# Chunked scan of a Mamba-2 layer: both parts of y on channel partitions, the first chunk's state product left out, accumulators swapped by group

### Which function is being tuned?

```python
def ssd_scan(x, dt, A, Bm, Cm, s0):            # G=4 groups, E=8 heads each, P=64 channels, N=128 states
    ...                                        # 8 chunks of Q=128 tokens; s0 is zero for the prompt
    a_cs = jnp.cumsum(dt * A, axis=2)
    xdt = x * dt[..., None]
    ...
    y_diag = jnp.einsum('bclsge,bcsgep->bclgep', cb[..., None] * decay, xdt)
    to_end = jnp.exp(a_cs[:, :, -1:] - a_cs)
    chunk_states = jnp.einsum('bcsgn,bcsgep->bcgepn', Bm, xdt * to_end[..., None])
    chunk_decay = jnp.exp(a_cs[:, :, -1])
    def step(s, inp):
        dec, st = inp
        return dec[..., None, None] * s + st, s
    s_fin, s_in = lax.scan(step, s0, ...)
    y_off = jnp.einsum('bclgn,bcgepn->bclgep', Cm, s_in) * jnp.exp(a_cs)[..., None]
    y = (y_diag + y_off).reshape((b, L) + x.shape[3:])
    return y, s_fin
...
    y = y + d_skip.astype(f32).reshape(G, E)[..., None] * xs
    yg = y.reshape(b, L, G, E * P) * jax.nn.silu(z.astype(f32)).reshape(b, L, G, E * P)
    yg = yg * lax.rsqrt(jnp.mean(yg * yg, axis=-1, keepdims=True) + EPS)
```

### What was edited?

The product with the entering state is taken as four matmuls per chunk with the state as weights, so that its result has channels on partitions like the other part; its scale, `exp(a_cs)` spread over partitions, is loaded by DMA and exponentiated by ScalarE (`e_load`, `e_exp`), VectorE multiplies and adds, and nothing is turned back. In the first chunk of a group, where the entering state is zero, this part is left out, and the state is copied instead of decayed and added. The scaling of x to `xde` goes from one VectorE instruction to eight on ScalarE. The chunk products alternate between the accumulators by group, the four z tiles are all projected in the other one, and the first z tile is projected partly ahead of the chunks (6 of 8 parts) and partly in them. Their `silu` comes after the chunks. Cut to its core:

```diff
-        dta = a("dta", [P, 9, G * E])
+        dta = Area(a.at)("dta", [P, 9, G * E])
+        eacs1 = a("eacs1", [P, XT, P])
         acs_p = a("acs_p", [P, TT, G * E])
-        acs_e = a("acs_e", [P, TT, G * E])
         toe = a("toe", [P, TT, G * E])
         cdec = a("cdec", [P, TT, G * E])
...
-        y_nat = a("y_nat", [P, 512])
+        eacs0_at = a.at
+        s_out = a("s_out", [P, 512])
+        eacs = [Area(eacs0_at)("eacs0", [P, XT, P]), eacs1]
         S = a("S", [P, 512])
-        s_out = y_nat
         st = a("st", [P, 2, XT, N])
...
             def ssm_group(g, last):
+                ca, za = g % 2, 1 - g % 2
+
                 def chunk_in(c):
                     m = TT * g + c
                     cs = slice(c * P, (c + 1) * P)
-                    if c == 1:
+                    if c:
                         pe.wait_ge(xde_ready, m)
-                    elif c:
-                        pe.wait_ge(y_back, m - 1)
                     for i in range(XT):
                         ins = pe.transpose(M0[:, i * P:(i + 1) * P], xb[:, i, cs], ident)
                     ins.then_inc(x_turned, 1)
...
                     pe.transpose(M1[:, P:2 * P], bc[:, 0, cs], ident).then_inc(cb_done, 1)
 
                 def chunk_off(c):
-                    if c:
-                        pe.wait_ge(ynat_ready, TT * g + c)
-                    pe.wait_ge(s_ready, 9 * g + c + 1)
-                    pe.matmul(acc[1][:, 1024:1536], bc[:, 1, c * P:(c + 1) * P], S[:, :], start=True, stop=True).then_inc(yoff_done, 1)
+                    pe.wait_ge(s_ready, TT * g + c)
+                    pe.wait_ge(yoff_scaled, (TT - 1) * g + c - 1)
+                    for i in range(XT):
+                        ins = pe.matmul(acc[ca][:, 1024 + i * P:1024 + (i + 1) * P], S[:, i * P:(i + 1) * P], bc[:, 1, c * P:(c + 1) * P],
+                                        start=True, stop=True)
+                    ins.then_inc(yoff_done, 1)
 
...
                     for e in range(E):
                         half = slice(64 * (e % 2), 64 * (e % 2) + 64)
-                        ins = pe.matmul(acc[1][half, e // 2 * P:(e // 2 + 1) * P], xdt[:, c % 2, e * 64:(e + 1) * 64], dec[m % 3][:, e, :],
+                        ins = pe.matmul(acc[ca][half, e // 2 * P:(e // 2 + 1) * P], xdt[:, c % 2, e * 64:(e + 1) * 64], dec[m % 3][:, e, :],
                                         start=e < 2, stop=e >= E - 2)
                     ins.then_inc(ydiag_done, 1)
                     pe.wait_ge(xde_ready, m + 1)
                     pe.wait_ge(bnat_ready, m + 1)
-                    pe.matmul(acc[1][:, 512:1024], b_nat[:, c % 2, :], xde[:, c % 2, :], start=True, stop=True).then_inc(s_done, 1)
-
-                def chunk_out(c):
-                    m = TT * g + c
-                    pe.wait_ge(ynat_ready, m + 1)
-                    if c < TT - 1:
-                        pe.wait_ge(xde_ready, m + 2)
-                    else:
-                        pe.wait_ge(y_back, m)
-                    for i in range(XT):
-                        ins = pe.transpose(M0[:, i * P:(i + 1) * P], y_nat[:, i * P:(i + 1) * P], ident)
-                    ins.then_inc(y_turned, 1)
-
-                if g:
-                    project(1)
-                else:
-                    project(0)
+                    pe.matmul(acc[ca][:, 512:1024], b_nat[:, c % 2, :], xde[:, c % 2, :], start=True, stop=True).then_inc(s_done, 1)
+
+                project(za if g else ca)
...
-                for a in (0, 1, 0, 1) if g else (1, 0, 1):
+                for a in (ca, za, ca) if g else (za, ca):
                     project(a)
 
+                fills = ((2, 2), (1, 2), (1, 2), (1, 2), (1, 2), (2, 2), (1, 2), (1, 2))
+                k = KT
+
+                def fill(n):
+                    nonlocal k, unit
+                    for _ in range(n):
+                        if k == KT:
+                            unit = take()
+                            begin(za)
+                            k = 0
+                        project_part(za, unit[0], unit[1], (k,))
+                        k += 1
+
+                unit = None
+                fill(6)
                 pe.wait_ge(conved, 6 * g + 6)
                 chunk_in(0)
-                all_moved(1)
-                fills = ((1, 1, 1), (1, 1, 1), (1, 1, 0), (1, 1, 1), (1, 1, 1), (1, 1, 0), (1, 2, 1), (1, 2, 1))
-                k = KT
-
-                def fill(n, k, unit):
-                    project_part(0, unit[0], unit[1], range(k, k + n))
-
-                for c in range(TT):
+                all_moved(ca)
+                fill(fills[0][0])
+                chunk_in(1)
+                chunk_diag(0)
+                fill(fills[0][1])
+                for c in range(1, TT):
                     chunk_off(c)
                     if c < TT - 1:
                         chunk_in(c + 1)
-                    if k == KT:
-                        unit = take()
-                        begin(0)
-                        k = 0
-                    f0, f1, f2 = fills[c]
-                    fill(f0, k, unit)
+                    fill(fills[c][0])
                     chunk_diag(c)
-                    fill(f1, k + f0, unit)
-                    chunk_out(c)
-                    fill(f2, k + f0 + f1, unit)
-                    k += f0 + f1 + f2
-
-                pe.wait_ge(s_ready, 9 * g + 9)
-                pe.wait_ge(y_back, 8 * g + 8)
+                    fill(fills[c][1])
+
+                pe.wait_ge(s_ready, 8 * g + 8)
+                pe.wait_ge(xde_ready, 8 * g + 8)
                 for i in range(XT):
                     ins = pe.transpose(M0[:, i * P:(i + 1) * P], S[:, i * P:(i + 1) * P], ident)
                 ins.then_inc(s_turned, 1)
                 pe.wait_ge(ydiag_added, 8 * g + 8)
+                pe.wait_ge(yoff_scaled, 7 * g + 7)
                 if not last:
-                    project(1)
+                    project(ca)
...
+            def e_load(g, c):
+                if c == 2:
+                    act.wait_ge(s_stored, 16 * g + 1)
+                elif c > 2:
+                    act.wait_ge(y_back, (TT - 1) * g + c - 2)
+                elif g:
+                    act.wait_ge(y_back, (TT - 1) * g)
+                for half in range(2):
+                    act.dma_start(eacs[c % 2][64 * half:64 * half + 64, :, :],
+                                  acs_rows[c, E * g + half:E * g + E:2, :].partition_broadcast(64)).then_inc(e_loaded, 16)
+
+            def e_exp(g, c):
+                act.wait_ge(e_loaded, 32 * ((TT - 1) * g + c))
+                act.activation(eacs[c % 2][:, :, :], eacs[c % 2][:, :, :], ACT.Exp).then_inc(e_ready, 1)
+
...
                 def chunk_parts(c):
+                    m = TT * g + c
                     b_natural(c)
-                    act.wait_ge(x_turned, TT * g + c + 1)
+                    if not c:
+                        act.wait_ge(bc_stored, 16 * (g + 1))
+                    elif c >= 2:
+                        act.wait_ge(s_done, m - 1)
+                    act.wait_ge(xdt_ready, m + 1)
+                    for e in range(E):
+                        h = E * g + e
+                        ins = act.activation(xde[:, c % 2, e * 64:(e + 1) * 64], M0[:, e * 64:(e + 1) * 64], ACT.Copy,
+                                             scale=toe[:, c, h:h + 1])
+                    ins.then_inc(xde_ready, 1)
+                    act.wait_ge(x_turned, m + 1)
                     for i in range(XT):
                         own = xb[:, i, c * P:(c + 1) * P]
                         ins = act.activation(own, own, ACT.Copy, scale=dsk[:, XT * g + i:XT * g + i + 1])
...
-                z_in(0, 1, ACT.Silu)
                 chunk_parts(0)
-                for c in range(TT):
-                    if c < TT - 1:
-                        chunk_parts(c + 1)
+                for c in range(TT - 1):
+                    if c:
+                        e_load(g, c + 1)
+                    chunk_parts(c + 1)
+                    if c in (0, 5):
+                        z_in(0 if not c else 2, za, ACT.Copy)
+                    if c:
+                        e_exp(g, c + 1)
                     if 1 <= c < TT - 2:
                         decays(g, c + 2)
                     if c < TT - 3:
                         act.wait_ge(ydiag_done, TT * g + c + 1)
                         decay_load(g, c + 3)
                     if c == 2:
-                        z_in(1, 0, ACT.Copy)
-                    if c == 5:
-                        z_in(2, 0, ACT.Copy)
-                        for i in (1, 2):
-                            if i == 2:
-                                act.wait_ge(moved[0], t.taken[0] + 1)
-                            act.activation(zb[:, i, :], zb[:, i, :], ACT.Silu).then_inc(z_ready, 1)
-                z_in(3, 0, ACT.Silu)
+                        z_in(1, za, ACT.Copy)
+                act.wait_ge(moved[za], t.taken[za] + 1)
+                for i in range(XT - 1):
```

(128 more changed lines are left out.)

### What did one profiled run look like?

The page is one execution under the profiler, slowest core; times in us unless marked ns, Lnnn a source line. Parts: engine busy times, 40 slices in busy tenths (PEclk is TensorE's granted clock), DMA queues, the critical chain, the costliest instruction groups (busy, mean ns, idle before and its releaser), DMA issues.

```text
span 2304.1 us, 35238 instructions
## 1 busy us (share of the span) xinstructions
PE 2223.0 (96%) x14625; PEld 2124.5 (92%) x14625; DVE 1278.4 (55%) x1925; ACT 728.8 (32%) x1340; POOL 850.0 (37%) x437
## 2 busy tenths in 40 slices
PE   7999999999999999999999999999999999999997
PEld 7989999999999999899889889989988998899987
DVE  4655355332323336445595783687378368774456
ACT  4532011000000003422355653355255335342235
POOL 0014435333333445332203544553354444343321
PEclk9999999999999999999999999999999999999999
DMA  7641111111111112433312322242232224143332
GB/s 235 203 138 51 42 50 46 44 49 46 46 46 46 46 46 85 144 123 110 112 37 81 105 88 65 73 126 82 60 108 90 60 76 128 42 138 120 119 130 92
DMA packets 256712, 202.99 MB, mean 88 GB/s; under 512 B 7483, under 2 KB 239627, under 8 KB 255541
## 3 DMA queue, kind: packets, MB, share of 16 engines
q1 hardware_dynamic: 206302, 128.81, 19.0%
q10 hardware_dynamic: 50279, 72.35, 9.3%
HBM read 180.68 MB, written 21.14 MB: 88 GB/s over the span
## 4 chain that ended last, share of the span: by engine, by line
PE 78%; DVE 13%; ACT 4%; DMA 3%; issue 2%; ACTq 0%; DVEq 0%; SPq 0%
PE acc L805 43%; PE acc L834 12%; PE acc L1102 5%; PE acc L998 2%; PE acc L862 2%; PE acc L1249 2%; DVE bc L2519 1%; PE acc L1406 1%; PE acc L1401 1%; DMA w_raw<-in_w_xa_k 1%; PE acc L1391 1%; PE acc L1216 1%; DVE xsq_sum L2225 1%; PE acc L1048 1%; PE M L1230 1%
## 5 line engine op out<-in xcount | busy, mean ns | idle before, releaser
L668 POOL TENSOR_TENSOR w_hi<-w_raw,zero 128x1024 fp32r<-128x1024 f32 x147 | 291.1, 1980 | 1131.5 <-PE acc L805 787.5
L805 PE MATMUL acc<-h_hi,w_hi 128*128 128x344 f32 x2472 | 553.2, 332 | 11.0 <-DVE q_lo L2364 4.3
L805 PE MATMUL acc<-h_lo,w_hi 128*128 128x344 f32 x2472 | 527.1, 322 | 0.0
L805 PE MATMUL acc<-h_hi,w_lo 128*128 128x344 f32 x2472 | 524.1, 320 | 0.0
L805 PEld LDWEIGHTS acc<-h_hi,w_hi 128*128 128x128 f32 x2472 | 414.1, 189 | 33.1 <-issue 23.8
L805 PEld LDWEIGHTS acc<-h_lo,w_hi 128*128 128x128 f32 x2472 | 420.1, 190 | 0.0
L805 PEld LDWEIGHTS acc<-h_hi,w_lo 128*128 128x128 f32 x2472 | 415.0, 189 | 0.0
L671 POOL TENSOR_TENSOR w_lo<-w_raw,w_hi 128x1024 fp32r<-128x1024 f32 x147 | 390.3, 2655 | 11.6
L2217 DVE TENSOR_TENSOR x<-acc,x 128x1032 f32<-128x1032 f32 x144 | 177.0, 1231 | 280.1 <-PE acc L834 217.6
L2519 DVE SCALAR_TENSOR_TENSOR xb<-raw,prm,xb 128x1024 f32<-128x1024 f32 x48 | 95.9, 1999 | 112.9 <-ACT xb L1880 111.7
L1744 ACT ACTIVATE prob<-M,mx,nrstd 128x256 f32<-128x256 f32 x64 | 36.1, 565 | 173.1 <-DVE mx L2394 140.6
(11 more groups left out here) (386 smaller groups left out, 3937.7 us busy)
## 6 DMA issues: line engine op xcount, KB each, us to landing
w_raw<-in_w_in_even SPq DMA_DIRECT2D x48, 512.0 KB, 3.9
w_raw<-in_w_in_odd SPq DMA_DIRECT2D x41, 512.0 KB, 3.8
cache<-in_cache_mem_k ACTq DMA_DIRECT2D x16, 1024.0 KB, 7.7
cache<-in_cache_mem_v ACTq DMA_DIRECT2D x16, 1024.0 KB, 5.1
dec<-acs_rows ACTq DMA_DIRECT2D x32, 512.0 KB, 3.7
w_raw<-in_w_xa_k SPq DMA_DIRECT2D x16, 512.0 KB, 5.8
w_raw<-in_w_xa_v SPq DMA_DIRECT2D x16, 512.0 KB, 4.2
w_raw<-in_w_out_even SPq DMA_DIRECT2D x16, 512.0 KB, 3.6
```

The lines of the kernel that those rows point to most:

```text
L668: pool.tensor_tensor(hi, raw_ap, zcol.to_broadcast([P, width]), ALU.add).then_inc(w_hi_done, 1)
L805: ins = pe.matmul(acc[a][:, n * 512:n * 512 + CH], wt[:, s, w], mv[:, k, n * CH:(n + 1) * CH], start=(k == 0 and j == 0), stop=(k == KT - ...
```

### How fast was the old version?

| what | value |
|---|---|
| time, median of 3 runs | 2300.73 us (2299.78 to 2303.31) |
| the profiled execution: time, span | 2305.95 us, 2304.1 us |
| TensorE matmul busy | 2223.0 us, 96% of the span |
| VectorE, ScalarE, GpSimd busy | 1278.4, 728.8, 850.0 us (55%, 32%, 37%) |
| granted TensorE clock | 0.992 of full speed |
| chunks of one group (1482 to 1550 us): TensorE, VectorE, ScalarE busy | 66.16, 57.15, 35.98 of 68.00 us |

### What did the forecast say?

TensorE was taken to bound the scan, busy for 66.16 of 68.00 us of a group's chunks. The terms -15 - 6 + 18 summed to -3 us, giving 2298 us, between 2285 and 2310.

### Faster or slower?

Run time went up by 1.0%.

The kernel after takes 2324.42 us (median, 2323.82 to 2330.01) beside 2301.49 us (2299.78 to 2303.31) of the kernel before in the same runs: the ratio is 1.0102, 95% interval 1.0089 to 1.0115. It is about 23 us slower. The profiled execution took 2323.82 us.

A forecast was written before the change was run, and what follows sets the result against it.

The forecast's parts named there:

- turns of y and first state product, four groups: TensorE, per group: eight turns of y at 0.36 us and one 0.9 us state product go, 15 us for four groups.
- waits at the chunks that go: TensorE's two waits at the chunks, 3.6 and 2.4 us in total, should mostly go: another 6 us.
- waits at the start of a group (convolution, first z move): New TensorE waits per group: about 1.8 us for the convolution, 2.6 us for the first z move; 18 us in all.
- second and third z moves: ScalarE's later moves of z tiles out of the accumulator in the chunks: the sum gave them no wait.
- four narrow matmuls cost what the wide one did: State product on TensorE: as four narrower matmuls it should cost what the one wide matmul did.
- the transfers of the scale should land in time: DMA loads of y's scale in the chunks: expected in time, with no wait in the sum.
- The rival that was priced: ScalarE, about 2.4 us more per chunk, paces chunks; TensorE loses 0.5 us each, 16 us, about 2314 us; slower overall 0.27.

### Why was the prediction wrong?

**The main cause.** The change took some 17 us of work from TensorE, but TensorE then waited 28 us more and lost some 8 us to half the clock behind these waits. The waits have two independent sources: the start of each group, where the projection that used to cover the last convolution was cut from eight parts to six and the z accumulator is handed over early; and ScalarE, whose round per chunk has grown to about that of TensorE and now has a load in it that it issues only one chunk ahead and late in its own order. With the first z tile put back ahead of the chunks the kernel took 2308.0 us, with the load left out 2308.7 us, and with both 2288.2 us, where the changed kernel took 2324.4 and the kernel before 2301 to 2303. (Without the load the scale of y is not computed rightly; these two kernels show what the load costs and are no kernels to use.) With all work kept, the first z tile put back and the load issued ahead of the decay's `exp` and of the next decay load, it took 2295.8 us, ratio 0.9970 (0.9959 to 0.9981) to the kernel before.

**The sum, term by term**, from the two traces:

| term | predicted | measured |
|---|---|---|
| turns of y and first state product, four groups | -15 us | about -16.9 us |
| waits at the chunks that go | -6 us | -6.4 us (3.6 + 2.4 + 1.4 before, 1.0 after) |
| waits at the start of a group (convolution, first z move) | +18 us | +16.4 us (4 x (1.78 + 2.32)) |
| second and third z moves | 0 | +18.0 us (27.3 - 4 x 2.32) |
| work at half the clock behind z waits | 0 | +8.3 us |
| a stretch at half the clock behind the scan that did not come again | 0 | -1.5 us |
| sum | -3 us | +17.9 us; the spans differ by 17.9 |

The measured -16.9 is what is left of each group from the turn of the sample rows to the turn of the state without waits and without the loss to the clock. In the second group that took 115.86 us before with 1.84 us of waits, and 120.71 us after with 8.68 us of waits and 2.1 us lost to the clock: 114.0 less 109.9 is 4.1 us. The four groups give 4.2, 4.1, 4.4 and 4.1 us.

**What held.** That TensorE sets the time of the scan, that four narrow matmuls cost what the wide one did (0.89 us against 0.86), roughly what the turned y and the first state product were worth (15 us foreseen, 16.9 found), and the two waits at the start of a group: 1.8 us for the convolution and 2.6 us for the first z move were foreseen, 1.78 and 2.32 came.

**What failed: the sum had no term for ScalarE in the chunks.** The prediction left the second and third z moves at nothing, and its only ground was that "the transfers of the scale should land in time"; ScalarE's added work stood in a rival alone. The two later moves cost 18.0 us of waits, and with the 8.3 us at half the clock that is 26 us which the sum did not have. The transfers kept VectorE, which uses the scale, waiting once in 28 times (1.65 us), but they came too late for ScalarE, which waits for them in order, ahead of the decays and of the z move (10.8 us in all). In the second group the load for chunk 3 was issued at 1508.52 us, its `exp` began at 1515.37 after 2.40 us of idling, then came 3.5 us of decays, and at 1519.33 the z move. From `exp` to `exp` this round of ScalarE took 10.2 us, the next one, without a wait, 7.8, where a chunk of TensorE takes 8.0 (1506.41 to 1514.41): what one late load costs is hardly made up in the next round, because ScalarE's work alone fills nearly a chunk of TensorE. So TensorE stands at the next hand-overs of the z accumulator: 3.3 us on average at the second, 1.2 at the third. Busy time hid it: ScalarE was busy for 54.47 of 76 us in these chunks. What counts is the length of its in-order round, with the DMA in it.

**The rival that was priced.** The strongest way to slower was put as ScalarE becoming the pace, at 0.5 us per chunk and 2314 us in all. This is what happened in kind: the z moves came late. TensorE was not held up in every chunk, though, but at two hand-overs in each group, and it waited for no decay. The reason was put as ScalarE's added work alone; the runs show the work and the load together. With the eight scalings put back on VectorE the z waits fell from 27.3 to 4.6 us, although ScalarE then waited 40.7 us for the load; with the load left out, and the scalings kept, they fell to 16.6. The first of these kernels still took 2311.3 us, because VectorE, busy for 67.04 of 76 us in a group's chunks instead of 57.16, then was late with the state (17.0 us of waits of TensorE). The price of 16 us is near the 18.0 us of the later z waits, but as it was made up (0.5 us in each of 32 chunks) that is partly luck, and it had nothing for the clock.

**The clock.** Behind five of the twelve z waits TensorE ran at the lower level: the granted clock was 0.50 in the 2.9 us behind the 4.26 us wait, and nine projection matmuls took 2.85 us instead of 1.58. Over four groups that is 8.3 us (1.6, 2.1, 3.0 and 1.6). The Trainium skill, "TensorE: Matmul & The Clock Gate", section on the HAM clock gate, says that the array's clock passes a gate with two states only, half and full rate, and that the throttled one is its resting state; the 0.50 agrees with the first, and the second no run here shows. A wait of TensorE costs more than its own length here: 8.3 us on 27.3.

**The place in the DMA queue.** The scale's load stood behind a 512 KB load of a decay matrix on ScalarE's queue, issued 0.4 us before it. The Trainium skill, "DMA: Bandwidth & Descriptors", section on queues, rings and completion order, says that SP and ScalarE own one ring row each and that each DMA engine consumes descriptors in ring order. With the load issued ahead of the decay matrix's, ScalarE waited for the scale no more, where it had waited 13.2 us with the z tile ahead alone; this agrees. But in that run the load was also issued some 2.8 us earlier against its use (medians of 6.7 and 3.9 us between issue and use), while its landing took only about 1 us less (3.6 and 4.6 us). So the earlier issue weighs more than the place in the queue; neither was run by itself.

**What moved when one part was undone.** With the z moves given to VectorE the kernel took 2311.5 us: TensorE then waited 16.0 us for VectorE's moves and 7.5 us for the state, and VectorE waited for ScalarE. ScalarE's lateness reached TensorE by another consumer; to take one consumer away named the next.

### What carries over to other kernels?

When work goes to an engine with idle time, do not compare busy shares: write down its loop for one round in program order, with every DMA that it issues and waits for itself, and compare that length with the round of the engine that sets the time. A load that is issued late in the loop and needed early in the next round makes its landing time a part of that loop, and it hurts when the loop's work alone is already as long as the round. And count what a wait does to the bottleneck's clock: here 8.3 us were added to 27.3 us of waits.

### What did the runs show of the hardware?

- The split of one VectorE instruction (0.68 us in the kernel before, and again where it was put back) into eight ScalarE instructions of 64 columns cost 1.59 us up to the next: about 0.2 us each.
- A VectorE addition whose operands all lie in SBUF took 1.25 us in the row below, 0.68 us in most chunks and up to 2.20 us; the additions from PSUM that it replaces took 0.67 to 0.69 us, all 32. Why is not shown. VectorE's timeline after:

```profile
1504.56 1.25 DVE L2663 TENSOR_TENSOR xb<-xb,eacs 128x512 f32<-128x512 f32 x1
```

- The same 2.32 us wait of TensorE was followed by half the clock in three of four groups and by the full clock in the other. Behind the scan a wait of 1.87 us was followed by half the clock in the kernel before, at a cost of 1.5 us, and one of 2.22 us in the same place after was not.
